# A hybrid decoder layer on eight cores: banks, load order and layer norm sums rearranged

### Which function is being tuned?

```python
def mixer_inputs(h, w_in):
    N, T, _ = h.shape
    q, k, v, a, g = jnp.split(h @ w_in, [ATT_WIDTH, 2 * ATT_WIDTH, 3 * ATT_WIDTH,
                                         3 * ATT_WIDTH + CONV_WIDTH], axis=-1)
    shp = (N, T, N_ATT_HEADS, HEAD_DIM)
    u = a * jax.nn.sigmoid(g)
    return q.reshape(shp), k.reshape(shp), v.reshape(shp), u

def mixer_outputs(att, u_full, conv_w, conv_b, ln_g, ln_b, w_out):
    N, T = att.shape[:2]
    c = jax.nn.silu(layernorm(causal_dwconv(u_full, conv_w, conv_b), ln_g, ln_b))
    return jnp.concatenate([att.reshape(N, T, ATT_WIDTH), c], axis=-1) @ w_out

def mem_kv(mem, g, w_k, w_v):
    N, M, _ = mem.shape
    m = rmsnorm(mem, g)
    return ((m @ w_k).reshape(N, M, X_HEADS, X_HEAD_DIM),
            (m @ w_v).reshape(N, M, X_HEADS, X_HEAD_DIM))

def reference(...):
...
        q, k, v, u = mixer_inputs(rmsnorm(xs, norm_mix_g[l]), w_in[l])
        kc = jnp.concatenate([cache_win_k[l].astype(k.dtype), k], axis=1)
        vc = jnp.concatenate([cache_win_v[l].astype(v.dtype), v], axis=1)
        att = dilated_attention_sample(q, kc, vc, rpb_table, buf_len)
        u_full = jnp.concatenate([cache_conv[l].astype(u.dtype), u], axis=1)
        xs = xs + mixer_outputs(att, u_full, conv_w[l], conv_b[l], conv_ln_g[l], conv_ln_b[l], w_out[l])
        s_wk.append(kc[:, -buf_len:])
        s_wv.append(vc[:, -buf_len:])
        s_conv.append(u_full[:, -(CONV_K - 1):])
        xs = xs + cross_attend(rmsnorm(xs, norm_x_g[l]), cache_mem_k[l], cache_mem_v[l], w_xq[l], w_xo[l])
        xs = xs + swiglu(rmsnorm(xs, norm_ffn_g[l]), w_ffn_gate[l], w_ffn_up[l], w_ffn_down[l])
```

### What was edited?

- A0, G0, A1 and G1 all take banks of the second four (before, A1 and G1 took banks of the first four); G1's low part is made by VectorE ahead of the first key half, and ScalarE makes the high parts behind A1 and G1 ahead of the two tanh.
- GpSimd scales x (xg) before it waits for the table writes; the first load of cached keys is issued ahead of the first bias.
- GpSimd makes the low part of the memory (memory_low) in the last turn of the loop instead of behind it; it issues the load of the cached values (vs) in front of M1's low part. SyncE issues all five stores of these values in front of the load of O2, instead of one behind O0 and four behind O2.
- The loads of the sample's memory keys and values (cmk, cmv) are issued behind the first times_gain.
- ScalarE reads the second memory slice (M1) ahead of the last two softmaxes. The 124 steps of the convolution are cut at 23, 46, 69, 90 and 101 instead of in six equal parts.
- L1 moves behind M4, L2 in front of SPV, with their readers on ScalarE and VectorE.

```diff
--- before.py
+++ after.py
@@ -144,7 +144,7 @@
 def main_units():
     names = []
     for w, j in ORDER:
-        if (w, j) in (("A", 0), ("G", 0)):
+        if w in ("A", "G"):
             continue
         if w in ("K", "V"):
             names += [(w, j, 0), (w, j, 1)]
@@ -157,7 +157,7 @@
 
 
 def aux_units():
-    names = [("A", 0), ("G", 0), ("N1", 0), ("N1", 1)]
+    names = [("N1", 0), ("N1", 1), ("A", 0), ("G", 0), ("A", 1), ("G", 1)]
     for c in range(1, PAIRS + 1):
         names += [("VT", c - 1, i) for i in range(2)]
         if c >= 2:
@@ -166,7 +166,7 @@
         if c == 3:
             names.append(("NM",))
         names += [("PT", c - 1, h, i) for h in range(2) for i in range(2)]
-    names += [("L1",)] + [("SPT", i) for i in range(3)] + [("PV", PAIRS - 1), ("SPV",), ("L2",), ("SOT",)]
+    names += [("SPT", i) for i in range(3)] + [("L1",), ("PV", PAIRS - 1), ("L2",), ("SPV",), ("SOT",)]
     names += [("N", 0)]
     names += [("X", 0), ("X", 1), ("X", 2), ("X", 3), ("XS",)]
     names += [("XST",), ("XPT", 0), ("XPT", 1), ("XAS",), ("XA", 0), ("XA", 1), ("XAT",)]
@@ -464,6 +464,10 @@
                 sp.dma_start(A["out_v"][:, c * P:(c + 1) * P], v_nat[c % 2][:, 0, :]).then_inc(v_out[c % 2], 16)
 
             for n in LOADS:
+                if n == SLICE["O", 2] // 2:
+                    sp.wait_ge(vs_in, 16)
+                    for i in range(VS_PIECES):
+                        store_values(i)
                 load_pair(n)
                 if n == SLICE["K", 2] // 2:
                     sp.wait_ge(tabs_stored, 48)
@@ -507,12 +511,6 @@
                 if n == SLICE["M", 6] // 2:
                     store_v(5)
                     sp.dma_start(A["out_vs"], vs_new[:, :]).then_inc(stored, 16)
-                if n == SLICE["O", 0] // 2:
-                    sp.wait_ge(vs_in, 16)
-                    store_values(0)
-                if n == SLICE["O", 2] // 2:
-                    for i in range(1, VS_PIECES):
-                        store_values(i)
                 if n == SLICE["FG", 4] // 2:
                     sp.wait_ge(mk_made, KC)
                     sp.dma_start(A["out_mk"], mk_T[:, :, 0:MEM_OUT]).then_inc(stored, 16)
@@ -572,6 +570,14 @@
             for t, name in ((g_tab, "g_scratch"), (e_tab, "e_scratch"), (o_tab, "o_scratch")):
                 pool.dma_start(A[name], t[:, :]).then_inc(tabs_stored, 16)
 
+            pool.wait_ge(vec_in, 16)
+            for k in range(KC):
+                pool.wait_ge(x_in[k], 16)
+
+            pool.wait_ge(h_lo, KC)
+            pool.tensor_tensor(xg[:, :, :], x_all[:, :, 0:OT], vec[:, V_MIX:V_MIX + KC].unsqueeze(2).broadcast_to([P, KC, OT]),
+                               ALU.mult).then_inc(xg_made, 1)
+
             pool.wait_ge(tabs_stored, 48)
 
             def load_strip(head):
@@ -583,13 +589,6 @@
             pool.dma_start(kmask[:, :], A["kmask"].partition_broadcast(P)).then_inc(mask_in, 16)
             load_strip(0)
             load_strip(1)
-            pool.wait_ge(vec_in, 16)
-            for k in range(KC):
-                pool.wait_ge(x_in[k], 16)
-
-            pool.wait_ge(summed, KC - 1)
-            pool.tensor_tensor(xg[:, :, :], x_all[:, :, 0:OT], vec[:, V_MIX:V_MIX + KC].unsqueeze(2).broadcast_to([P, KC, OT]),
-                               ALU.mult).then_inc(xg_made, 1)
 
             def load_keys(k):
                 if k >= 2:
@@ -643,15 +642,15 @@
                     pool.tensor_tensor(m_part[:, k, 1, :], mem[:, k, :], m_part[:, k, 0, :].bitcast(F32), ALU.subtract)\
                         .then_inc(m_lo, 1)
 
+            pool.wait_ge(squared, KC)
+            load_keys(0)
             build_bias(0, 0)
             low_part(pool, lo_by_pool, ("K", 1))
             build_bias(0, 1)
-            load_keys(0)
-
-            pool.wait_ge(h_lo, KC)
-            pool.wait_ge(squared, KC)
             load_keys(1)
             for c in range(1, PAIRS):
+                if c == PAIRS - 1:
+                    memory_low()
                 low_part(pool, lo_by_pool, ("V", c))
                 low_part(pool, lo_by_pool, ("K", c + 1) if c < PAIRS - 1 else ("M", 0))
                 if c == 1:
@@ -662,11 +661,10 @@
                 build_bias(c, 1)
                 if c == 1:
                     load_memory()
-            memory_low()
-            low_part(pool, lo_by_pool, ("M", 1))
 
             pool.wait_ge(*multiplied(("V", PAIRS - 1)))
             pool.dma_start(vs[:, :, :], A["vs"]).then_inc(vs_in, 16)
+            low_part(pool, lo_by_pool, ("M", 1))
             for j in range(2, 8):
                 low_part(pool, lo_by_pool, ("M", j))
 
@@ -675,8 +673,6 @@
                 pool.wait_ge(k_out[i], 16 * PAIRS // 2)
                 pool.wait_ge(v_out[i], 16 * PAIRS // 2)
             pool.memset(q_xs[:, :, :], 0.0).then_inc(qxs_set, 1)
-            pool.dma_start(cmk_T[:, :, :], A["cmk"].rearrange("(k p) m -> p k m", p=P)).then_inc(cm_in, 16)
-            pool.dma_start(cmv[:, :, :], A["cmv"].rearrange("(t p) c -> p t c", p=P)).then_inc(cm_in, 16)
 
             def times_gain(turn, gain):
 
@@ -696,6 +692,8 @@
                             .then_inc(tile_summed, 1)
 
             times_gain(0, V_X)
+            pool.dma_start(cmk_T[:, :, :], A["cmk"].rearrange("(k p) m -> p k m", p=P)).then_inc(cm_in, 16)
+            pool.dma_start(cmv[:, :, :], A["cmv"].rearrange("(t p) c -> p t c", p=P)).then_inc(cm_in, 16)
             times_gain(1, V_FFN)
             times_gain(2, V_FIN)
 
@@ -904,8 +902,6 @@
             turn_p(c - 1, 0)
             turn_p(c - 1, 1)
             memory(3)
-            ln_sums("L1", yc, (conv_step, 2 + len(CONV)))
-
             pe.wait_ge(s_exp, 1)
             for i in range(3):
                 out, ready = take("SPT", i)
@@ -915,8 +911,10 @@
                                         ident[0:SROWS, 0:SROWS])
                 last.then_inc(ready, 1)
             memory(4)
+            ln_sums("L1", yc, (conv_step, 2 + len(CONV)))
             values(c - 1)
             memory(5)
+            ln_sums("L2", ln_t, (ln_act, 1))
 
             pe.wait_ge(vs_in, 16)
             pe.wait_ge(sp_turned, 3)
@@ -928,7 +926,6 @@
                     last = pe.matmul(out[rows, 0:2 * P], pT_s[0:n, t, rows], vs[:, t, cols] if t < KT else vs_new[:, cols],
                                      start=t == 0, stop=t == KT)
             last.then_inc(ready, 1)
-            ln_sums("L2", ln_t, (ln_act, 1))
             memory(6)
             pe.wait_ge(s_scaled, 1)
             out, ready = take("SOT")
@@ -1094,11 +1091,11 @@
                 src, done = filled(act, "N1", i)
                 act.activation(tok_inv[:, a:a + n], src[:, 0:n], ACT.Sqrt, bias=eps[:, 0:1], scale=1.0 / D).then_inc(done, 1)
             next_high(("G", 0))
+            next_high(("A", 1))
+            next_high(("G", 1))
             for c in range(2):
                 act.wait_ge(glu_g, 2 * c + 2)
                 act.activation(glu_t, glu_t, ACT.Tanh, scale=0.5).then_inc(glu_t_made, 1)
-            next_high(("A", 1))
-            next_high(("G", 1))
 
             def read_turned_v(c):
                 if c >= 2:
@@ -1196,17 +1193,15 @@
             c = PAIRS
             read_turned_v(c - 1)
             read_values(c - 2)
+            read_memory(1)
             softmax(c - 1, 0)
             softmax(c - 1, 1)
-            read_memory(1)
             read_memory(2)
             act.wait_ge(s_stat, 2)
             act.activation(srow[:, :], srow[:, :], ACT.Exp, bias=sstat[:, 1:2], accum_out=sstat[:, 2:3]).then_inc(s_exp, 1)
             read_turned_p(c - 1, 0)
             read_turned_p(c - 1, 1)
             read_memory(3)
-            act.wait_ge(ln_dve, 2)
-            act.activation(ln_t[:, :, :], yc[:, :, :], ACT.Square).then_inc(ln_act, 1)
             for i in range(3):
                 src, done = filled(act, "SPT", i)
                 n = min(4, KT - 4 * i)
@@ -1218,11 +1213,12 @@
                 read_up(act, "SPT", i)
                 act.sem_inc(sp_turned, 1)
             read_memory(4)
+            act.wait_ge(ln_dve, 2)
+            act.activation(ln_t[:, :, :], yc[:, :, :], ACT.Square).then_inc(ln_act, 1)
             read_values(PAIRS - 1)
             read_memory(5)
             src, done = filled(act, "L2")
             act.activation(rms[:, 0:OT], src[:, 0:OT], ACT.Sqrt, bias=eps[:, 0:1], scale=1.0 / CW).then_inc(done, 1)
-            read_memory(6)
 
             act.wait_ge(ln_dve, 6)
             for c in range(2):
@@ -1230,6 +1226,7 @@
                                scale=half_vec[:, c:c + 1]).then_inc(ln_act, 1)
             act.wait_ge(ln_act, 3)
             act.activation(ln_t[:, :, :], ln_z[:, :, :], ACT.Tanh).then_inc(ln_act, 1)
+            read_memory(6)
             read_memory(7)
 
             def square_tile(turn, k):
@@ -1351,6 +1348,8 @@
                         read_up(dve, "N1", i)
                         dve.reciprocal(tok_inv[:, at], tok_inv[:, at]).then_inc(inverted, 1)
```

(20 more changed lines are left out.)

### Where does the old version spend its time?

The page is one execution under the profiler, slowest core; times in us unless marked ns, Lnnn a source line. Parts: engine busy times, 40 slices in busy tenths (PEclk is TensorE's granted clock), DMA queues, the critical chain, the costliest instruction groups (busy, mean ns, idle before and its releaser), DMA issues.

```text
span 429.7 us, 7806 instructions; the slowest of 8 cores (422.4 to 429.7 us)
## 1 busy us (share of the span) xinstructions
PE 403.5 (94%) x3095; PEld 376.8 (88%) x3095; DVE 190.6 (44%) x497; ACT 129.4 (30%) x251; POOL 148.4 (35%) x202
## 2 busy tenths in 40 slices
PE   7997899999999998879978999999999999999994
PEld 6997898989898987777876898799999999999993
DVE  2898333659697758870302315411333333320002
ACT  4952231234335434464313313432200000010000
POOL 7944467582837449255124300015000000001220
PEclk9999999999999999989996999999999999999998
DMA  7959999999999994978999959209999999899601
GB/s 193 334 196 204 259 201 307 213 294 216 257 230 203 188 152 137 327 318 249 282 332 327 361 178 320 108 13 290 272 282 284 281 283 287 284 290 279 220 0 52
DMA packets 22171, 102.10 MB, mean 238 GB/s; under 512 B 4732, under 2 KB 7512, under 8 KB 13836
## 3 DMA queue, kind: packets, MB, share of 16 engines
q1 hardware_dynamic: 18576, 85.71, 65.2%
q0 software_dynamic: 3392, 15.85, 16.9%
q10 hardware_dynamic: 168, 0.06, 0.1%
HBM read 91.90 MB, written 14.45 MB: 247 GB/s over the span
## 4 chain that ended last, share of the span: by engine, by line
PE 70%; DMA 13%; POOL 6%; DVE 5%; ACT 3%; issue 1%; SPq 1%; DVEq 0%; ACTq 0%; POOLq 0%
PE bank L739 28%; PE bank L723 20%; PE bank L1040 9%; PE bank L882 6%; DMA raw<-w_dram 6%; DMA out_vcs_dram<-vs 4%; DVE yc L1431 3%; PE bank L804 2%; POOL w_lo L392 2%; POOL f_tab L559 2%; PE bank L823 1%; DMA o_scratch_dram<-o_tab 1%; POOL g_tab L564 1%; ACT w_hi L1056 1%; PE bank L812 1%
## 5 line engine op out<-in xcount | busy, mean ns | idle before, releaser
L739 PEld LDWEIGHTS bank<-xn,raw 128*128 128x128 f32 x832 | 96.5, 190 | 1.0 <-issue 1.0
L739 PE MATMUL bank<-xn,raw 128*128 128x136 f32 x832 | 96.8, 279 | 0.6 <-issue 0.6
L723 PE MATMUL bank<-h,w_hi 128*128 128x356 f32 (+1 forms) x384 | 79.4, 324 | 3.4 <-DVE k_new L1357 1.3
L685 POOL TENSOR_SCALAR xn<-xT,vec 128x136 f32<-128x136 f32 x24 | 18.1, 753 | 186.1 <-DVEq L1544 186.0
L723 PEld LDWEIGHTS bank<-h,w_hi 128*128 128x128 f32 x384 | 63.9, 188 | 5.5 <-issue 2.7
L392 POOL TENSOR_TENSOR w_lo<-raw,w_hi 128x1024 fp32r<-128x1024 f32 x18 | 44.7, 2483 | 61.6 <-ACT w_hi L1056 61.5
L1056 ACT ACTIVATE w_hi<-raw 128x1024 fp32r<-128x1024 f32 x30 | 31.4, 1053 | 59.4 <-PE bank L723 24.3
L723 PE MATMUL bank<-h,w_lo 128*128 128x356 f32 (+1 forms) x192 | 48.7, 321 | 0.0
L739 PE MATMUL bank<-mixT,raw 128*128 128x136 f32 x352 | 41.9, 280 | 1.0 <-issue 0.9
L739 PEld LDWEIGHTS bank<-mixT,raw 128*128 128x128 f32 x352 | 41.3, 190 | 1.5 <-issue 1.1
L1040 PE MATMUL bank<-gated,raw 128*128 128x136 f32 x352 | 40.9, 279 | 0.0
(11 more groups left out here) (203 smaller groups left out, 539.8 us busy)
## 6 DMA issues: line engine op xcount, KB each, us to landing
raw<-w_dram SPq DMA_DIRECT2D x63, 1024.0 KB, 6.5
ks_T<-ks_dram POOLq DMA_DIRECT2D x5, 768.0 KB, 11.9
out_ks_dram<-ks_T SPq DMA_DIRECT2D x5, 768.0 KB, 9.9
vs<-vs_dram POOLq DMA_DIRECT2D x1, 3840.0 KB, 18.2
out_vcs_dram<-vs SPq DMA_DIRECT2D x5, 768.0 KB, 13.3
strip<-e_scratch_dram POOLq DMA_DIRECT2D x12, 256.0 KB, 8.7
x_all<-x_dram SPq DMA_DIRECT2D x8, 356.0 KB, 9.4
out_ck_dram<-ck_dram SPq DMA_DIRECT2D x3, 768.0 KB
```

Of the source, the lines that this page charges most:

```text
L685: pool.tensor_scalar(xn2[:, k, :], xT[:, k, :], vec[:, gain + k:gain + k + 1], None, ALU.mult)\
L723: last = pe.matmul(out[:, 0:cn], wt[i][:, w], rhs[:, kc, part, c0:c0 + cn], start=kc == 0 and m == 0, stop=kc == KC - 1 and m == 2)
L739: last = pe.matmul(out[:, 0:OT], w[:, kc * P:(kc + 1) * P], rhs[:, kc, 0:OT], start=kc == 0, stop=kc == KC - 1)
```

### How long did it take before?

| | |
|---|---|
| median of 3 runs | 430.67 us |
| profiled execution | 431.64 us |
| span of its slowest core, 6 | 429.7 us |
| spans of the eight cores | 422.4 to 429.7 us |
| TensorE busy | 403.5 us, 94% |
| VectorE busy | 190.6 us, 44% |
| ScalarE busy | 129.4 us, 30% |
| GpSimd busy | 148.4 us, 35% |
| moved by DMA | 102.10 MB, 238 GB/s on average |

### What was expected?

TensorE, busy 94% of the span, was taken to set the time, so only its waits and the slower clock after them could go: 4.4 + 2.4 + 3.5 + 1.3 + 1.1 = 12.7 us off 430.7 gives 418, range 412 to 425 us.

### What happened to the run time?

Faster: a run takes 1.5% less time than it did.

The changed kernel took 424.01 us against 430.73 us before, a ratio of 0.9847 with a 95% interval of 0.9826 to 0.9867: 6.7 us less. Beside other runs of the kernel before, on another chip, the same kernel gave 424.44 us and 0.9844 (0.9794 to 0.9894). Medians are over all executions of a kernel, a few of which fell in a slower state of the chip (the fourth of the changed kernel took 445.5 us); ratios and intervals compare the others alone.

What follows compares the result with a forecast made beforehand.

Steps and rivals of the forecast that it cites:

- a sum of 12.7 us: TensorE waits and slow clock on the slowest core forecast to go: 4.4 + 2.4 + 3.5 + 1.3 + 1.1 us.
- the late terms: Forecast gains from the first memory slice on, including the first memory values' wait and slow clock behind it: 10.1 us.
- one term: In front of the second key slice: waits for VectorE's bank and GpSimd's low part, 1.3 us each, forecast to go.
- The outcome held likeliest: Whole kernel: faster by over 2%, chance 0.74, against 0.23 within 2% and 0.03 slower by over 2%.
- The 4.4 us in front of M8: TensorE's wait ahead of the first memory-value slice on the slowest core, forecast to go: 4.4 us.
- the 2.4 us of slow clock behind it: After the first memory-value wait: 24 matmuls took 8.35 us against twice 2.97 us; the 2.4 us more was to go.
- The reason given, the earlier store: Cached values loaded some 7 us sooner and stored in one go, so the waiting weight load comes sooner; 4.4 us goes.
- a danger: Cached memory keys and values, loaded after the residual pass, could land behind first use: about 434 us.
- The wait of TensorE for the convolution's sum: Layer norm sums moved and convolution spread anew remove this wait: 1.1 us on the slowest core, 4.8 us on core 0.
- the early one: Around the second key slice: freed banks and earlier GpSimd work were to remove TensorE's waits, 1.3 us each.
- the 1.3 us goes: A and G no longer share banks with the keys, so the 1.3 us wait for VectorE's late-freed bank goes.
- the 3.5 us goes: Waits for GpSimd's low parts, 3.5 us, go through earlier scaling of x and earlier reading of the second memory slice.

### Why was the prediction right, and where it was not?

The forecast was 418 us, from a sum of 12.7 us, and the range of 412 to 425 us; the kernel took 424.0 us, 6.7 us less than before. The direction and the late terms held; one term had the wrong sign. That the time still lies in the range is in part luck: with late terms as small as forecast, and the early loss as it was, it would have been about 426.7 us (an estimate from the spans below). The outcome held likeliest, a gain of over 2%, did not come.

The main cause of the gain is that the weights of M8, the first slice of memory values, now land in time. Their load may start only when the cached values have been stored. On the slowest core it was issued at 214.3 us before and landed 10.8 us later, and TensorE stood 4.4 us; with the change it was issued at 205.7 us and landed 8.1 us later, 8.8 us ahead of M8. Before, four of the eight cores waited there, 2.3 to 4.4 us, the slowest core longest; what the four others gained came from the shorter stretch ahead of M8, told below. Two moves of traffic make the weights land earlier: the cached values are loaded and stored earlier, and the 2 MB of memory keys and values are loaded later. With both put back the kernel took 432.8 us, a ratio of 1.0035 (0.9995 to 1.0075) to the kernel before, and TensorE stood 4.1 to 6.8 us in front of M8 on all eight cores. With either one alone put back it stood at most 0.6 us, and the ratios were 0.9812 (values) and 0.9900 (memory).

- The 4.4 us in front of M8 and the 2.4 us of slow clock behind it were forecast to go, and went: 24 matmuls took 5.60 us instead of 8.35. In the kernel before, the granted clock from 222 to 232 us was 0.71 of full speed, so it was for a part of the time at the lower of its two levels, 1.2 GHz, after a wait of 4.4 us. The reason given, the earlier store, is one of two that were each enough. It did its part: with the memory loads alone back in their old place the weights still took 11.4 to 13.6 us to land, but M8 did not wait, as their load was issued earlier. With the old place of the values' traffic alone the store ended late, at 212.5 us on one core, but the weights landed in 6.9 us, since the memory loads no longer ran beside them. The moved memory loads, which the forecast named only as a danger, were thus a second remedy. That danger did not come: on the slowest core they were issued at 234.5 and 235.5 us and landed 11.2 and 14.6 us later, over 10 us ahead of their first use at 260.7 us.
- The wait of TensorE for the convolution's sum was forecast to go: 1.1 us on the slowest core, 4.8 us on core 0. It is still 1.4 us on all cores, and a wait of 1.3 us for VectorE's scaling of the last probabilities is new. Yet the stretch from the first memory slice to the first output slice fell from 44.8 to 49.4 us, depending on the core, to 40.5 us on all. The 4.8 us shrank on the cores that had it, and the wait of 2.2 us for GpSimd's low part of the fourth memory slice (M3) is gone. A slower clock went with them: on core 0 before, the granted clock was 0.89 from 180 to 190 us and 0.76 from 190 to 200 us; on the slowest core after, it was 1.00 from 165 to 222 us. By itself this bought little: with both kinds of traffic put back the stretch was still 40.5 us, but from the first memory slice to the first memory values it took 57.4 to 59.3 us over the cores, against 55.9 to 61.9 us before: TensorE lost most of it again in front of M8.
- The step that failed is the early one: "the 1.3 us goes" for the bank that VectorE frees late, and "the 3.5 us goes" in so far as 1.3 us of it, a wait for GpSimd's low part, stood in front of K1, the second key slice. Nothing was set against these gains for what GpSimd's work, moved earlier, does to VectorE and to its own order. The wait for the bank did go, but the start of K1 moved from 49.5 to 52.3 us, over the cores, to 52.7 to 55.5 us instead of being earlier by 2.6 us; and on the slowest cores the first memory slice began 5.5 us later. About 8 us were lost against the forecast there, and the late terms, 12.8 us instead of 10.1, gave some back.

What stood in place of that step has two faces, and one experiment took both away. The earlier load did what it was to do: K1's high part was begun at 38 to 41 us instead of 45 to 49. But GpSimd's work after it moved too. On four cores GpSimd's low part (2.4 us) and biases (four instructions, 2.1 us in sum) ran beside the instructions on VectorE of the gated unit (GLU) that makes the convolution's input. These have two inputs in SBUF, and one that took 0.29 us alone took 2.44 us, until GpSimd's low part ended. VectorE then read Q about 6 us late, and TensorE stood 4.9 to 6.4 us in front of K1 for the bank that this reading frees. On the other four the bias strips landed late, K1's low part stood in GpSimd's order behind the first bias, and TensorE waited 2.3 to 4.1 us for it. With the low part put in front of the bias and the biases behind the GLU, the kernel took 418.3 us against 424.4 us for the changed kernel on the same chip (ratios to the kernel before 0.9708, interval 0.9679 to 0.9738, and 0.9844, interval 0.9794 to 0.9894), and K1 began at 49.0 to 51.3 us. With only a wait for the GLU in front of both, the GLU was short again and the kernel no faster (424.5 us), since K1 then waited 4.7 to 5.5 us for its low part: this face alone is enough to spend the gain. That the other alone is enough too is read from the four cores that showed it, and was not run.

A smaller cost of the early part is seen in the traces and was not isolated. GpSimd's scaling of x, 2.0 us long, moved from 31 to 32 us to 22 to 26 us, beside VectorE's low part of A0 or sums of squares. On three cores that low part took 3.5 to 3.6 instead of 1.2 us, and TensorE waited 1.9 to 2.0 us for it; on three others it waited 2.2 to 2.4 us for the sums of squares. This may be why the freed bank did not bring Q forward on most cores: Q began at 41.5 to 43.3 us before and at 40.8 to 43.6 us after.

What stays open: what the moved traffic would give in the kernel before, without the shorter stretch ahead of M8, as only its removal from the changed kernel was run; how the 4 to 9 us won between the first memory slice and the first output slice divide between the convolution's new cut, the moved sums and the earlier reading of M1, as none was run alone; and whether the memory loads' place alone is worth time (ratios 0.9900 with it put back and 0.9844 with the change on the same chip, with intervals that overlap and no wait in front of M8 in the profile).

### What carries over to other kernels?

When a load is made earlier, follow the engine that it sets free: work of GpSimd that had waited for data can start beside VectorE instructions with two inputs in memory and hold them for its whole length. Put the piece that TensorE waits for first in that engine's order, and what is needed later behind the neighbour's critical stretch. Before shortening a stretch in front of a slice whose weights wait for something else, here a store, look at when these will land: of the 4 to 9 us won ahead of the first memory values hardly any stayed, 58.4 against 59.6 us over the cores on average, while both the store and the memory loads beside the weights were in their old places.

### What did the runs show of the hardware?

- A VectorE instruction of 128x16 elements with both inputs in SBUF took 1.56 us beside a GpSimd bias and 0.17 us without it. It was not slowed in proportion; it ended with GpSimd's instruction. Not every such meeting costs this: on core 0 three of them beside GpSimd instructions of 0.3 to 0.6 us kept 0.29, 0.18 and 0.16 us, and one of 8 elements beside a low part took 2.94 us. VectorE's reciprocal (2.38 us) and its instructions that read a bank (0.53 us) kept their length beside GpSimd.
- The same 1,024 KB load, that of M8's weights, landed 5.3 to 7.5 us after its issue over the cores, with other weight loads alone about it (values' traffic put back), and 10.4 to 14.0 us after it with 2 MB of memory loads, issued 8 to 13 us earlier, still under way (both kinds put back). The Trainium skill, page Trainium Kernel Development and Optimization, section Key Constraints, has the loads of all queues run on the same 16 DMA engines; these loads came from GpSimd's and SyncE's queues, and the trace agrees.
- The clock behind a wait: behind the 6.4 us in front of K1 the granted clock from 49 to 66 us was 0.80, and 48 matmuls took 10.20 us instead of 8.03; so the wait cost about 2.2 us more than its length. On two cores that had waited 2.3 us there, the stretch from K1 to the first memory slice took 113.5 and 113.6 us, against 115.7 us on this one.
